# Order of GpSimd's work at the start of the sample attention: constants for the scores ahead of the first V page requests

### Which function is being tuned?

```python
def fox_attend_sample(q, k, v, logf, pool_k, pool_v, pool_lf, page_table):
    B, T, H, Dh = q.shape
    k_past = pool_k[page_table].reshape(B, -1, H, Dh)
    v_past = pool_v[page_table].reshape(B, -1, H, Dh)
    lf_past = pool_lf[page_table].reshape(B, -1, H)
    ...
    Fk = jnp.cumsum(jnp.concatenate([lf_past.astype(F32), logf], axis=1), axis=1).transpose(0, 2, 1)
    Fq = Fk[..., P:]
    s = jnp.einsum('bqhd,bkhd->bhqk', q, k_all, preferred_element_type=F32) * (Dh ** -0.5)
    s = s + Fq[..., :, None] - Fk[..., None, :]
    ...
    p = jax.nn.softmax(jnp.where(mask, s, -jnp.inf), axis=-1)
    return jnp.einsum('bhqk,bkhd->bqhd', p.astype(v_all.dtype), v_all)
```

### What does the change do?

GpSimd's steps ahead of the first sequence get another order. Before the first 8 V requests it now clears all constants of the scores (`ones_row`, `qx`, `Fh`, `spread`, `Fl`, `pT`, `vn`); `own` is made right after these requests, ahead of the V requests of the second sequence. The counts of `consts` that VectorE and SyncE wait for follow the new order. No operation is added or taken away.

```diff
@@ sync
                 else:
-                    sp.wait_ge(consts, 4)
+                    sp.wait_ge(consts, 7)
                 sp.dma_start(vn[:TS, i % 2, :], ...)
@@ gpsimd
             step = Chain(pool, consts)
+            step(pool.memset(ones_row[:], 1.0))
             step(pool.memset(qx[:], 0.0))
-            step(pool.memset(ones_row[:], 1.0))
+            step(pool.memset(Fh[NB * H:, :].bitcast(F32), 0.0))
+            step(pool.memset(spread[:].bitcast(F32), 0.0))
+            step(pool.memset(Fl[NB * H:, :].bitcast(F32), 0.0))
             step(pool.memset(pT[:, NPG, :], 0.0))
             step(pool.memset(vn[:], 0.0))
             for g in range(NPG):
                 load(pool, vp[:, 0, g, :], pool_v, g, v_in[0])
-            step(pool.memset(spread[:].bitcast(F32), 0.0))
-            step(pool.memset(Fh[NB * H:, :].bitcast(F32), 0.0))
-            step(pool.memset(Fl[NB * H:, :].bitcast(F32), 0.0))
-            for g in range(NPG):
-                load(pool, vp[:, 1, g, :], pool_v, NPG + g, v_in[1])
             step(pool.memset(own[:], 1.0))
             step(pool.affine_select(own[:], ...))
             step(pool.affine_select(own[:], ...))
+            for g in range(NPG):
+                load(pool, vp[:, 1, g, :], pool_v, NPG + g, v_in[1])
@@ vector
-            dve.wait_ge(consts, 1)
+            dve.wait_ge(consts, 2)
             (copies into qx)
-            dve.wait_ge(consts, 2)
+            dve.wait_ge(consts, 1)
             (scan with ones_row)
-            dve.wait_ge(consts, 7)
+            dve.wait_ge(consts, 5)
             dve.tensor_scalar(Fh[rows, PAST:], later[rows], NEG, None, ALU.mult).then_inc(masks_done, 1)
```

### What did one profiled run look like?

How to read it: one execution, slowest core, us unless ns; L and a number is a source line. 1 busy time by engine, 2 the same in 40 slices (tenths; PEclk the granted TensorE clock), 3 DMA queues, 4 the chain that set the end, 5 groups by cost and what they waited for, 6 DMA issues and landing times. The chain is left out here.

```text
span 4314.6 us, 64516 instructions
## 1 busy us (share of the span) xinstructions
PE 3725.1 (86%) x23773; PEld 3538.1 (82%) x23773; DVE 2314.8 (54%) x4068; ACT 1030.3 (24%) x1872; POOL 1314.6 (30%) x1034
## 2 busy tenths in 40 slices
PE   8998588865777879999999799857885899999997
PEld 8998477844655779999998799757884899999996
DVE  3155688535551246556565666237764166565654
ACT  2000233126763121111111222013541111111113
POOL 4222233213212334333332233223433233232321
PEclk9999699866888989999999999877886999999997
DMA  5254221022017221111110222222323111111111
GB/s 178 78 159 159 74 60 26 7 72 63 24 30 283 85 42 56 34 53 34 53 34 22 60 90 81 85 71 60 82 55 90 34 59 34 53 34 53 35 43 50
DMA packets 372296, 290.74 MB, mean 67 GB/s; under 512 B 100815, under 2 KB 338703, under 8 KB 371781
## 3 DMA queue, kind: packets, MB, share of 16 engines
q1 hardware_dynamic: 318952, 214.50, 17.2%
q10 hardware_dynamic: 48060, 57.33, 3.9%
q0 software_dynamic: 5120, 16.78, 1.1%
HBM read 216.46 MB, written 74.06 MB: 67 GB/s over the span
## 5 line engine op out<-in xcount | busy, mean ns | idle before, releaser
L982 PE MATMUL fup_acc<-ffn_high,fup_wh 128*128 128x364 f32 (+1 forms) x2112 | 699.3, 331 | 44.9 <-POOL fup_wl L906 40.6
L983 PE MATMUL fup_acc<-ffn_low,fup_wh 128*128 128x364 f32 (+1 forms) x2112 | 697.9, 330 | 0.0
L984 PE MATMUL fup_acc<-ffn_high,fup_wl 128*128 128x364 f32 (+1 forms) x2112 | 695.7, 329 | 0.0
L982 PEld LDWEIGHTS fup_acc<-ffn_high,fup_wh 128*128 128x128 f32 x2112 | 400.2, 189 | 47.2 <-POOL fup_wl L906 39.7
L1163 DVE TENSOR_TENSOR trunk_xT<-fup_dn,trunk_xT 128x364 f32<-128x364 f32 x528 | 282.8, 536 | 255.8 <-PE fup_dn L1014 255.8
L983 PEld LDWEIGHTS fup_acc<-ffn_low,fup_wh 128*128 128x128 f32 x2112 | 400.2, 189 | 0.0
L984 PEld LDWEIGHTS fup_acc<-ffn_high,fup_wl 128*128 128x128 f32 x2112 | 400.0, 189 | 0.0
L1012 PE MATMUL fup_dn<-fup_gh,fup_dh 128*128 128x364 f32 (+1 forms) x1056 | 347.1, 329 | 0.0
L1013 PE MATMUL fup_dn<-fup_gl,fup_dh 128*128 128x364 f32 (+1 forms) x1056 | 346.1, 328 | 0.0
L1014 PE MATMUL fup_dn<-fup_gh,fup_dl 128*128 128x364 f32 (+1 forms) x1056 | 345.5, 327 | 0.0
L335 PE MATMUL p_acc<-p_wh,even_in_high 128*128 128x296 f32 (+1 forms) x936 | 281.4, 301 | 10.2 <-DVE even_in_low L374 7.5
(11 more groups left out here) (772 smaller groups left out, 8770.2 us busy)
## 6 DMA issues: line engine op xcount, KB each, us to landing
fup_ws<-in_ffn_w_up SPq DMA_DIRECT2D x88, 512.0 KB, 3.9
fup_ds<-in_ffn_w_down SPq DMA_DIRECT2D x22, 1024.0 KB, 5.9
fs_kp<-in_cache_fox_k SPq DMA_DIRECT2D x64, 256.0 KB, 5.6
fs_vp<-in_cache_fox_v POOLq DMA_DIRECT2D x64, 256.0 KB, 5.7
ev<-p_o ACTq DMA_DIRECT2D x104, 148.0 KB, 1.8
p_ws<-in_ev_w_in SPq DMA_DIRECT2D x12, 1184.0 KB, 7.0
qkv<-gqkv_conv ACTq DMA_DIRECT2D x24, 544.0 KB, 2.7
gqkv_ws<-in_od_w_in SPq DMA_DIRECT2D x24, 512.0 KB, 4.1
```

The costliest lines, as they stand in the source:

```text
L982: pe.matmul(ps, wh[:, b, k], xh[:, k, c0:c0 + w_], start=(k == 0), stop=False)
L983: pe.matmul(ps, wh[:, b, k], xl[:, k, c0:c0 + w_], start=False, stop=False)
L984: mm = pe.matmul(ps, wl[:, b, k], xh[:, k, c0:c0 + w_], start=False, stop=(k == KD - 1))
```

### How long did it take before?

| | before |
| --- | --- |
| time, median of 3 runs | 4323.81 us (4317.79 to 4332.73) |
| profiled execution | 4316.29 us, span 4314.6 us |
| busy: PE, DVE, POOL, ACT | 86%, 54%, 30%, 24% |
| POOL, first constant (L1847) starts | 1282.55 us |
| POOL, `vn` cleared (L1850), start and length | 1284.83 us, 0.96 us |
| POOL, first 8 V requests start | 1287.38 to 1295.49 us, one every 1.15 us |
| POOL, `own` (L1858, L1859, L1861) starts | 1309.17, 1309.78, 1310.52 us |
| DVE, first maximum (L2047) starts | 1311.90 us |
| PE, first values (L1927) start | 1322.23 us |
| PE, output projection starts | 1441.98 us |
| DMA share, GB/s, from 1282 to 1302 us | 0.84, 295 |
| DMA share, GB/s, from 1302 to 1312 us | 1.04, 382 |
| DMA share, GB/s, from 1312 to 1326 us | 0.16, 60 |

### Faster or slower?

The edit hardly moved the run time (-0.20%).

| | before | after |
| --- | --- | --- |
| median | 4319.67 us (22 runs, 4309.59 to 4332.73) | 4310.77 us (22 runs, 4298.29 to 4324.17) |
| ratio, 95% interval | | 0.9980 (0.9971 to 0.9989) |
| profiled execution, span | 4316.29 us, 4314.6 us | 4306.59 us, 4305.0 us |
| DMA share and GB/s, from 6 to 12 us after GpSimd's first constant | 0.94, 324 | 0.88, 256 |

The kernel is faster by 8.9 us in the medians; the interval, taken of 4319.67 us, says 4.8 to 12.5 us. In the profiled execution after, the stages ahead of this one happened to end later: GpSimd's first constant starts at 1289.09 us instead of 1282.55 us, so equal times from the start of the span no longer show equal work. From here on, times in the stage are differences to the start of GpSimd's first constant, called "in".

The account below looks back on a forecast made before the run. The prediction took the stage's start to be bound by a chain through GpSimd, to `Fl` and `own`, delaying the first maximum. Sum: 4323.8 - 6.9 = 4316.9 us; predicted 4317 us, range 4307 to 4326.

Parts of the forecast that it names:

- its class: Whole program: change in time within 0.3%, chance 0.84; faster by over 0.3% had 0.13, slower 0.03.
- its base: Whole program: time of the kernel before that the forecast started from, 4323.8 us.
- GpSimd's order: Start of the stage: three more constants first, about 3 x 1.0 us; `Fl` done near 1287.6, `own` near 1301.2.
- VectorE's copies into `qx` and its scan: VectorE before the scores: 1 us later, ending near 1291; its last step ends near 1294 instead of 1301.98.
- The scores were to start straight behind the keys: TensorE: scores start near 1299.3, 2.9 us sooner, and end near 1304.9.
- the maximum was to start 6.9 us sooner: VectorE after the scores: maximum starts near 1305.0 instead of 1311.9.
- what follows the maximum was to move along: Rest of the stage after the maximum: shifts with it, adding nothing to the 6.9 us.
- fewer pauses and sooner K pages: TensorE's pauses and K loads, with V starting later: may add 1 to 2 us of gain, not summed.
- The long wait for K of the fourth sequence: TensorE's 12.30 us wait: its loads are requested after the first values, so it shifts without shrinking or growing much.
- The strongest way to lose: Next K and V loads meet the second sequence's V backlog; the 12.30 us wait grows some 10 us, program 4327 us.
- Nothing later absorbs the gain: Program after the stage: the output projection starts when the stage ends, so the 6.9 us gain stays.

### Why was the prediction right?

The prediction held in its direction, its class (within 0.3%) and its range: 4317 us was forecast, 4307 to 4326 us as the range, and 4310.77 us measured. Its gain of 6.9 us stands against 8.9 us in the medians. Of the 6.2 us between forecast and measurement, 4.1 lie in its base: the kernel before takes 4319.67 us over 22 runs, and the three runs that the forecast started from had a median of 4323.81. The other 2 us are gain that the forecast left out.

- Main cause, shown: the first maximum stood behind two chains through GpSimd, the cleared `Fl` (a constant of the forget terms) ahead of the scores, and `own` ahead of `headmask`, the mask that VectorE copies from it before the maximum. In GpSimd's order the one was queued behind eight V page requests and the other behind sixteen, at 1.15 us each. With only `own` moved ahead of the second sequence's requests, the first values started 3.8 us sooner; with only the constants moved ahead of the first requests, 0.3 us sooner; with both, 8.9 and 10.7 us sooner in two traces.
- GpSimd's order was costed rightly: clearing the constants first was to have `Fl` cleared 5.0 us after GpSimd's first constant and `own` done after 18.7 us; measured 4.98 and 18.51 us.
- This step missed: VectorE's copies into `qx` and its scan were to shift by 1 us, and its last step to end 11.5 us after GpSimd's first constant. The copies took 4.92 us instead of 3.31, beside more of GpSimd's memsets than before, and the last step ended after 13.09 us. It cost nothing, as TensorE was still turning keys (until 16.1 us after GpSimd's first constant in one trace, 13.6 us in the other).
- The scores were to start straight behind the keys, and did; the maximum was to start 6.9 us sooner, and started 7.5 us sooner in the first trace of the changed kernel and 10.1 us in a second one. What the second trace has above the first is no merit of the forecast: there the second half of the keys was turned in 1.99 us instead of 3.68, at the granted clock of 1.00 instead of 0.50.
- The term that was sized too low: what follows the maximum was to move along, and the 1 to 2 us that fewer pauses and sooner K pages "may add" were left out of the sum. In the first trace they came to 2.0 us: 0.6 us up to the maximum (7.51 against 6.9) and 1.4 us from there to the first values (8.88 against 7.51). TensorE's pause before the probabilities fell from 5.2 and 5.9 us to 1.3 and 0.8 us, and 8 pages of them took 1.09 instead of 1.97 us. The second half of K was turned from 12.44 and 11.60 us after GpSimd's first constant, against 12.99 and 13.79 before; with the V requests later but `own` put back it was 12.49, with the V requests at their old place and `own` early 13.34. So all three traces with later V requests have K sooner than all three with early ones, 1.2 us between the means; from 6 to 12 us after the first constant the DMA engines moved 252 to 272 GB/s there against 304 to 324. The nearest two of the six are 0.5 us apart and two traces of one kernel up to 0.8, so the size is uncertain, and in the second trace, where `own` held the maximum, sooner K bought nothing there.
- The long wait for K of the fourth sequence was to shift without growing, and did not grow: 9.99 and 11.61 us after, 12.30 and 11.64 before. No part of the gain can be credited to it, as it scatters from 9.99 to 12.43 us in six traces.
- The strongest way to lose, that the next K and V loads run into a backlog of the second sequence's V pages, did not come, by a small margin. Before the change the DMA engines lay all but idle for some 13 us ahead of the next V requests (share 0.02, 7 GB/s, from 31.6 to 45.05 us after GpSimd's first constant). After it they were still at a share of 0.94 and 1.03 from 32 to 33 us, at 0.18 and 0.27 in the microsecond behind, and the next V requests started at 36.1 and 34.3 us: 3 and 1 us of idle DMA were left.
- Nothing later absorbs the gain as a whole: from GpSimd's first constant to the output projection the stage took 148.6 and 149.0 us instead of 159.4 and 159.5, 10.6 us less in the mean, inside the interval of 4.8 to 12.5 us of the whole program. But the 1.8 us between the first values of the two changed traces were gone at the wait for K of the fourth sequence (turned from 56.95 and 56.78 us after GpSimd's first constant); whether the loads set that time or it is chance was not tried. In the two first profiles the spans differ by 9.6 us: 10.8 us less in this stage, 6.5 us more ahead of it (1289.09 - 1282.55) and 5.3 us less behind it, in work that the change does not touch.

### What carries over to other kernels?

An engine that both prepares constants and requests pages is a queue: order it by when each item is first waited for, and count a page request as work (here 1.15 us each, eight in a row 9 us). When two waits of one engine lead to the same step, shortening one alone can be worth nothing, so follow the path past the first wait to the next before a gain is put down. Look also at how long the DMA engines lie idle before the next loads: here some 13 us before the change and 1 to 3 us after it, so, as an estimate from these stretches, a start earlier by another 1 to 3 us would meet loads still under way. Measure a change of 0.2% in the stage, from one fixed event to another: here the stage repeated to 0.1 us before and 0.4 us after, while whole runs of one kernel lay 23 us apart.

### What did the runs show of the hardware?

VectorE and GpSimd held each other up. A copy into `qx` takes 0.19 us at its shortest; beside GpSimd's memsets of 0.95 us the first one took 1.02 us. The timeline of VectorE after, 1291.0 to 1291.9 us:

```profile
1291.08 1.02 DVE L2011 COPY fs_qx<-fox_qTs 64x64 f32<-64x64 f32 x1 [1.92 <-POOL fs_qx L1848]
```

GpSimd's memset of `Fh` ran from 1291.11 to 1292.06 us, and the copy ended at 1292.10. The Trainium skill, "SBUF — State Buffer", section "Who interferes with whom", says that copy, cast and tensor_scalar of VectorE can enter a mode that uses the port pair shared with GpSimd, and that the second to come then waits in full. The trace agrees that the copy waits the memset out: it ends with it, 0.83 us over its 0.19. Which of the two came first the rows do not show, as the copy is on record 0.03 us ahead. When `own` alone was made earlier, beside VectorE's last steps to `Fl`, it went both ways: VectorE's tensor_scalar took 0.89 us instead of 0.41 and GpSimd's affine select 1.21 us instead of 0.68.

TensorE's clock was not the same in two executions of one program. In the changed kernel, 12 to 16 us after GpSimd's first constant, the granted clock was 0.50 (1.2 GHz) in one trace and 1.00 (2.4 GHz) in the other, at the same instructions; the scores ended 5.1 us apart, and the first values 1.8 us. Ahead of these keys TensorE had waited 2.22 us in the one and 1.19 us in the other. After pauses of 5.2, 5.9 and 8.2 us the probabilities were turned at the granted clock of 0.50 in every trace (1.97 us), after 0.5, 0.8 and 1.3 us at 1.00 (1.09 us). What set the clock in the keys was not tried.
